# Norm joints of a four-layer transformer kernel: column sums moved into the last tile, a new order on VectorE and GpSimd, and 14 unread products on TensorE

### Which function is being tuned?

```python
for l in range(DEPTH):                                   # first_block; second_block has the same frame
    h = rms_norm(x, mix_norm_pre[l]) * (1.0 + sc_m) + sh_m
    y = hybrid_mixer(h, ...)
    x = x + g_m * rms_norm(y, mix_norm_post[l])
    h = rms_norm(x, ffn_norm_pre[l]) * (1.0 + sc_f) + sh_f
    y = swiglu(h, w_gate_up[l], w_down[l])
    x = x + g_f * rms_norm(y, ffn_norm_post[l])

def rms_norm(x, w):
    return x * lax.rsqrt(jnp.mean(x * x, axis=-1, keepdims=True) + EPS) * w
```

### What was edited?

The one-column products over `acc`, `gain_sum` and `cross_sum` are issued ahead of the last chunk of the last weight tile (`first_columns`), where the joint issued them behind the last product. The last product `x*y` is made by VectorE from the PSUM bank and not from the `y` that ScalarE writes; ScalarE writes that `y` later (`last_output`). The cross sums are completed ahead of the first `spread`, and the mean of the new `x` is worked out while the spread runs. GpSimd now multiplies tiles 3, 6 and 7 and starts with tile 3; VectorE multiplies 0, 1, 2, 4 and 5, and reads the norm from `m.acc` in SBUF for all but tile 0. In each joint with a next input TensorE also makes 3, 4 and 7 products of the unit matrix (`beat`) into a bank that nothing reads.

```diff
@@ -285,6 +285,9 @@
             sp.dma_start(dst[at:at + 32], src[at + 32:at + 64]).then_inc(sem, 16)
             sp.dma_start(dst[at + 32:at + 64], src[at:at + 32]).then_inc(sem, 16)
 
+    def column(pe, dst, src, tb, w, start=False, stop=False):
+        return pe.matmul(dst, src[:, tb * P:(tb + 1) * P], w, start=start, stop=stop)
+
     OUT_SEMS = ("square_ready", "square_used", "y_ready", "cross_ready", "cross_used", "weights_set")
 
     def product_out(sems, t0, per, chunks, xh, xl, gain, gain_ready, ahead, hidden=None, after_start=None,
@@ -300,6 +303,16 @@
 
         def square(nb):
             return m.sq[:, 1, :] if nb == KD - 1 else ps[4 + nb % 2][:]
+
+        def first_columns(pe):
+            pe.wait_ge(cross_used if carry else square_used, KD - 1)
+            for tb in range(NT):
+                column(pe, ps[4][:, 2 * tb:2 * tb + 1], m.acc, tb, ones[:, 0:1], start=(tb == 0))
+            if carry:
+                for tb in range(NT):
+                    column(pe, ps[4][:, 2 * tb + 1:2 * tb + 2], gain_sum, tb, ones[:, 0:1])
+                for tb in range(NT):
+                    column(pe, ps[1][:, tb:tb + 1], cross_sum, tb, ones[:, 0:1], start=(tb == 0))
 
         def sync(sp):
             s.loads(sp, t0 + RING, n + (RING if ahead else 0))
@@ -338,6 +351,8 @@
                                       start=(c0 + c == 0), stop=(c0 + c == chunks - 1))
                     if c == 3:
                         last.then_inc(s.slot_done[0], 1)
+                    if t == n - 1 and c == s.width(t) // P - 2:
+                        first_columns(pe)
                 last.then_inc(s.slot_done[1], 1)
 
         def scalar(act):
@@ -358,14 +373,20 @@
                     s.done(act, t)
                     if nb == KD - 1:
                         act.activation(square(nb), ps[banks[nb % 2]][:], ACT.Square).then_inc(square_ready, 1)
-                    act.activation(m.y[:, nb, :], ps[banks[nb % 2]][:], ACT.Identity, scale=gain[:, nb:nb + 1])\
-                       .then_inc(y_ready, 1)
+                    if nb < KD - 1 or not carry:
+                        act.activation(m.y[:, nb, :], ps[banks[nb % 2]][:], ACT.Identity, scale=gain[:, nb:nb + 1])\
+                           .then_inc(y_ready, 1)
                     if nb < KD - 1:
                         if nb >= 2:
                             act.wait_ge(square_used, nb - 1)
                         act.activation(square(nb), ps[banks[nb % 2]][:], ACT.Square).then_inc(square_ready, 1)
             if ahead:
                 s.head(act, n + 1, 1)
+
+        def last_output(act):
+            act.wait_ge(cross_ready, KD)
+            act.activation(m.y[:, KD - 1, :], ps[banks[(KD - 1) % 2]][:], ACT.Identity, scale=gain[:, KD - 1:KD])\
+               .then_inc(y_ready, 1)
 
         def vector(dve):
             if carry:
@@ -375,12 +396,15 @@
                 dve.tensor_copy(last_gain[:, 1:2], gain_sq[:, KD - 1:KD]).then_inc(weights_set, 1)
             for nb in range(KD):
                 last = nb == KD - 1
-                if carry:
+                if carry and last:
+                    dve.wait_ge(square_ready, KD)
+                    dve.scalar_tensor_tensor(m.sq[:, 0, :], ps[banks[nb % 2]][:], gain[:, nb:nb + 1], m.x[:, nb, :],
+                                             ALU.mult, ALU.mult).then_inc(cross_ready, 1)
+                elif carry:
                     dve.wait_ge(y_ready, nb + 1)
                     if nb:
                         dve.wait_ge(cross_used, nb)
-                    dst = m.sq[:, 0, :] if last else ps[0][:]
-                    dve.tensor_tensor(dst, m.x[:, nb, :], m.y[:, nb, :], ALU.mult).then_inc(cross_ready, 1)
+                    dve.tensor_tensor(ps[0][:], m.x[:, nb, :], m.y[:, nb, :], ALU.mult).then_inc(cross_ready, 1)
                 if last:
                     break
                 dve.wait_ge(square_ready, nb + 1)
@@ -403,7 +427,9 @@
                     else:
                         ins = dve.tensor_copy(cross_sum, ps[0][:])
                     ins.then_inc(cross_used, 1)
-        return Stage(sync, gpsimd, tensor, scalar, vector)
+        stage = Stage(sync, gpsimd, tensor, scalar, vector)
+        stage.last_output = last_output
+        return stage
 
     START_SEMS = ("square_ready", "square_used", "xroot_ready", "xdiag_ready", "xinv_ready", "scaled_ready",
                   "h_head_ready", "h_ready", "order")
@@ -488,7 +514,7 @@
     J_SEMS = ("sum_ready", "root_ready", "col_ready", "inv_ready", "inv_copied", "mean_ready", "added_ready", "multiplied", "x_ready",
               "scaled_ready", "h_head_ready", "h_ready", "order")
 
-    def junction(sems, product, pre, cols=None):
+    def junction(sems, product, pre, last_output, cols=None):
 
 
 
@@ -497,11 +523,11 @@
         (sum_ready, root_ready, col_ready, inv_ready, inv_copied, mean_ready, added_ready, multiplied, x_ready,
          scaled_ready, head_ready, h_ready, order) = sems
         square_ready, square_used, y_ready, cross_ready, cross_used, _ = product
-        cross_sum, gain_sum = m.tmp[:, 0, :], m.tmp[:, 1, :]
         pairs = ps[4][:, 0:2 * NT].rearrange("p (b c) -> p b c", c=2)
         y_sum, z_sum, cross4 = pairs[:, :, 0], pairs[:, :, 1], ps[1][:, 0:NT]
 
-        OWN = 5
+        OWN = [0, 1, 2, 4, 5]
+        SHARED = [3, 6, 7]
 
         def gpsimd(pool):
             def multiply(k):
@@ -509,62 +535,58 @@
                 pool.tensor_tensor(m.y[:, k, :], m.y[:, k, :], m.acc[:], ALU.mult).then_inc(multiplied, 1)
 
             def update(k):
-                if k < OWN:
-                    pool.wait_ge(added_ready, k + 1)
+                if k in OWN:
+                    pool.wait_ge(added_ready, OWN.index(k) + 1)
                 else:
-                    pool.wait_ge(multiplied, k - OWN + 1)
+                    pool.wait_ge(multiplied, SHARED.index(k) + 1)
                 pool.tensor_tensor(m.x[:, k, :], m.x[:, k, :], m.y[:, k, :], ALU.add).then_inc(x_ready, 1)
 
+            pool.wait_ge(inv_copied, 1)
+            multiply(3)
             pool.wait_ge(x_ready, 1)
-            pool.wait_ge(inv_copied, 1)
-            pool.wait_ge(col_ready, 2)
             update(1)
             update(2)
-            multiply(5)
             update(3)
             multiply(6)
             update(4)
             update(5)
+            update(6)
             multiply(7)
-            update(6)
             update(7)
 
         def tensor(pe):
-            def column(dst, src, tb, w, start=False, stop=False):
-                return pe.matmul(dst, src[:, tb * P:(tb + 1) * P], w, start=start, stop=stop)
-
-            pe.wait_ge(cross_used if pre else square_used, KD - 1)
-            for tb in range(NT):
-                column(ps[4][:, 2 * tb:2 * tb + 1], m.acc, tb, ones[:, 0:1], start=(tb == 0))
-            if pre:
-                for tb in range(NT):
-                    column(ps[4][:, 2 * tb + 1:2 * tb + 2], gain_sum, tb, ones[:, 0:1])
+            def beat(n):
+                for _ in range(n if pre else 0):
+                    pe.matmul(ps[2][:, 0:P], ident, ident, start=True, stop=True)
+
+            beat(3)
             pe.wait_ge(square_ready, KD)
             w_ = last_gain if pre else last_gain[:, 0:1]
             for tb in range(NT):
-                ins = column(ps[4][:, 2 * tb:2 * tb + (2 if pre else 1)], m.sq[:, 1, :], tb, w_, stop=(tb == NT - 1))
+                ins = column(pe, ps[4][:, 2 * tb:2 * tb + (2 if pre else 1)], m.sq[:, 1, :], tb, w_, stop=(tb == NT - 1))
             ins.then_inc(sum_ready, 1)
             if pre:
+                pe.wait_ge(cross_ready, KD)
                 for tb in range(NT):
-                    column(ps[1][:, tb:tb + 1], cross_sum, tb, ones[:, 0:1], start=(tb == 0))
+                    ins = column(pe, ps[1][:, tb:tb + 1], m.sq[:, 0, :], tb, ones[:, 0:1], stop=(tb == NT - 1))
+                ins.then_inc(sum_ready, 1)
             pe.wait_ge(col_ready, 1)
             spread(pe, ps[5], inv4).then_inc(inv_ready, 1)
             if pre:
-                pe.wait_ge(cross_ready, KD)
-                for tb in range(NT):
-                    ins = column(ps[1][:, tb:tb + 1], m.sq[:, 0, :], tb, ones[:, 0:1], stop=(tb == NT - 1))
-                ins.then_inc(sum_ready, 1)
+                beat(4)
                 pe.wait_ge(col_ready, 2)
                 spread(pe, ps[4], xinv4).then_inc(inv_ready, 1)
+                beat(7)
 
         def scalar(act):
             act.wait_ge(sum_ready, 1)
             act.activation(root4, y_sum, ACT.Sqrt, bias=m.eps[:, 0:1], scale=1.0 / D).then_inc(root_ready, 1)
             if pre:
+                last_output(act)
+                act.wait_ge(mean_ready, 1)
+                act.activation(xroot4, mean4, ACT.Sqrt, bias=m.eps[:, 0:1], scale=1.0 / D).then_inc(root_ready, 1)
                 act.wait_ge(added_ready, 1)
                 act.activation(m.acc[:], ps[5][:], ACT.Copy).then_inc(inv_copied, 1)
```

(48 more changed lines are left out.)

### What does the profiler show before the change?

One profiled execution on the slowest core, in us unless ns is written; L12 is line 12 of the kernel. 1 busy time (PEld: TensorE's weight loads), 2 busy tenths in 40 slices (PEclk: granted clock), 3 DMA queues, 4 the chain that ended last, 5 costly groups with the idle time before them and its releaser, 6 DMA issues.

```text
span 3139.0 us, 40030 instructions
## 1 busy us (share of the span) xinstructions
PE 3038.9 (97%) x14910; PEld 2422.7 (77%) x14910; DVE 1677.1 (53%) x2917; ACT 1235.8 (39%) x2444; POOL 1394.7 (44%) x1196
## 2 busy tenths in 40 slices
PE   6999899999999999999999999999999999999998
PEld 5677778888776788888867687888887677888886
DVE  7787656623677553223385746554245656565521
ACT  3345432233345432233354534434334545343432
POOL 2331255545432254445542545444464335454443
PEclk9998899998999899999999999999999999999999
DMA  5422346632421122322331122232232211223222
GB/s 219 126 86 100 122 169 245 243 105 77 125 81 41 41 84 95 100 93 89 119 101 41 54 81 81 94 101 96 96 110 90 81 48 61 94 81 101 94 93 75
DMA packets 92977, 316.54 MB, mean 101 GB/s; under 512 B 12016, under 2 KB 12656, under 8 KB 92656
## 3 DMA queue, kind: packets, MB, share of 16 engines
q1 hardware_dynamic: 92784, 313.99, 30.1%
HBM read 301.36 MB, written 2.10 MB: 97 GB/s over the span
## 4 chain that ended last, share of the span: by engine, by line
PE 91%; DVE 5%; ACT 1%; issue 1%; DMA 1%; POOL 0%; SPq 0%; DVEq 0%; ACTq 0%
PE bank L199 24%; PE bank L200 23%; PE bank L201 23%; PE bank L1831 2%; PE bank L1852 2%; PE bank L1885 2%; PE bank L418 1%; PE bank L419 1%; DVE sel L1351 1%; PE bank L422 1%; PE bank L534 1%; PE bank L1118 1%; PE bank L958 1%; DVE small L1350 1%; PE bank L432 1%
## 5 line engine op out<-in xcount | busy, mean ns | idle before, releaser
L182 POOL TENSOR_TENSOR wl<-raw,wh 128x512 fp32r<-128x512 f32 (+1 forms) x952 | 1241.0, 1308 | 1571.8 <-ACT wh L171 1571.1
L171 ACT ACTIVATE wh<-raw 128x512 fp32r<-128x512 f32 (+1 forms) x952 | 587.7, 623 | 1369.9 <-PE bank L201 1273.2
L199 PE MATMUL bank<-hh,wh 128*128 128x512 f32 x2368 | 945.6, 399 | 0.8 <-DVE hl L1516 0.4
L200 PE MATMUL bank<-hl,wh 128*128 128x512 f32 x2368 | 925.2, 391 | 0.0
L201 PE MATMUL bank<-hh,wl 128*128 128x512 f32 x2368 | 924.9, 391 | 0.0
L199 PEld LDWEIGHTS bank<-hh,wh 128*128 128x128 f32 x2368 | 446.0, 188 | 128.7 <-issue 34.6
L201 PEld LDWEIGHTS bank<-hh,wl 128*128 128x128 f32 x2368 | 446.0, 188 | 95.5
L200 PEld LDWEIGHTS bank<-hl,wh 128*128 128x128 f32 x2368 | 446.3, 188 | 89.2 <-issue 0.5
L201 PE MATMUL bank<-hidh,wl 128*128 128x512 f32 x704 | 273.9, 389 | 0.0
L199 PE MATMUL bank<-hidh,wh 128*128 128x512 f32 x704 | 273.9, 389 | 0.0
L200 PE MATMUL bank<-hidl,wh 128*128 128x512 f32 x704 | 273.9, 389 | 0.0
(11 more groups left out here) (395 smaller groups left out, 4159.9 us busy)
## 6 DMA issues: line engine op xcount, KB each, us to landing
raw<-in_w SPq DMA_DIRECT2D x444, 512.0 KB, 3.4
mod_raw2a<-in_wmod SPq DMA_DIRECT2D x28, 512.0 KB, 4.6
mod_raw2b<-in_wmod SPq DMA_DIRECT2D x28, 512.0 KB, 4.8
mod_raw<-in_wmod SPq DMA_DIRECT2D x24, 512.0 KB, 4.2
raw<-in_w SPq DMA_DIRECT2D x32, 384.0 KB, 3.0
first_mods<-in_wmod SPq DMA_DIRECT2D x16, 512.0 KB, 13.8
tmp<-rawb SPq DMA_DIRECT2D x72, 64.0 KB, 2.4
turn<-sine SPq DMA_DIRECT2D x56, 64.0 KB, 2.0
```

Source lines behind the costliest of these rows:

```text
L171: act.activation(self.m.wh[:, t % 2, w_], self.m.raw[:, t % RING, w_], ACT.Copy)\
L182: pool.tensor_tensor(self.m.wl[:, t % 2, w_], self.m.raw[:, t % RING, w_], self.m.wh[:, t % 2, w_].bitcast(F32), ALU.subtract)\
L199: pe.matmul(out, wh, xh, start=start, stop=False)
L200: pe.matmul(out, wh, xl, start=False, stop=False)
```

### What were the times without the change?

| | |
|---|---|
| time, median of 3 | 3138.99 us |
| span of the profiled execution | 3139.0 us |
| TensorE (PE) busy | 3038.9 us, 97% |
| VectorE (DVE) busy | 1677.1 us, 53% |
| GpSimd (POOL) busy | 1394.7 us, 44% |
| ScalarE (ACT) busy | 1235.8 us, 39% |
| chain that ended last | PE 91%, DVE 5%, ACT 1%, issue 1%, DMA 1% |

### What did the forecast say?

TensorE was taken to bound the kernel and to wait at seven joints. From 3139 us, 0.9 to 1.7 us of delay left at each joint, 6 to 12 us in all, gave 3146 us, range 3122 to 3156.

### Faster or slower?

The edit cost 0.62% of the run time.

The changed kernel took 3158.85 us (median of 20 runs, 3155.21 to 3168.12) against 3143.95 us of the kernel before (20 runs, 3129.86 to 3158.22; the three runs known ahead of the prediction are among them): a ratio of 1.0062, 95% interval 1.0049 to 1.0076. It is slower, as the forecast of 3146 us had it, and lies above the range that was given with it.

What follows compares the result with a forecast made beforehand.

Steps and rivals of the forecast that it cites:

- VectorE and GpSimd take exclusive turns; four products put among GpSimd's ten operations: At each joint with a next input, VectorE's four 0.6 us products with two SBUF operands delay the last x by up to 2.4 us.
- Of this delay only 0.9 to 1.7 us are left in a joint, since TensorE ran 1.7 us behind VectorE's last input: TensorE's lag of some 1.7 us absorbs part of the delay; the rest, times seven joints, adds 6 to 12 us.
- The columns ahead of the last product bring the first spread 1.9 us later: Three one-column groups end the last product 2.7 us later; only about 0.8 us was on the path before.
- The earlier mean gives that back: In the first joint, the second spread and GpSimd's start stay near 395.5 despite the first spread coming about 1.9 us later.
- The unit products hold the clock, but late inputs make that useless: Full clock at the next stage's start would remove some 2.6 us of TensorE a joint, but TensorE only waits instead.
- The other side, 3122 to 3128 us, if the engines overlapped better: With better overlap and the clock held, TensorE gains 1.5 to 2.4 us a joint; faster by over 0.3% had chance 0.34.

### Why was the prediction right about the cause and too low about the time?

The main cause of the slowdown is one operand. VectorE reads the spread norm from its copy in SBUF where it read it from PSUM, so that four products in each joint have both inputs in SBUF, while GpSimd reads two tiles from SBUF too. The engines then take turns: VectorE's three products in a row went from 1.85 to 4.04 us, two of them from 0.68 to 1.75 us each, and GpSimd's multiply from a median of 1288 to 1736 ns. Shown from both sides: with this operand alone put into the kernel before, the time rose by a ratio of 1.0056 (1.0038 to 1.0073), nearly all of the change's 1.0062 (1.0049 to 1.0076); taken out of the changed kernel alone, the ratio fell to 1.0026 (1.0006 to 1.0045), and the seven joints together gave back 15.75 us, where they had lost 15.6. Of the 15.75, 2.0 us lie ahead of the first spread, where the operand plays no part and only TensorE's clock differed; behind it the operand was worth 13.75 us here and 14.0 us in the kernel before, 2.0 us a joint. All other parts of the change come to nothing together: with the norm from PSUM the joints sum to 178.66 us, and to 178.81 before the change.

The Trainium skill states this as a rule, on the page "SBUF — State Buffer", section "Who interferes with whom": a VectorE instruction with two SBUF inputs contends with a GpSimd instruction that reads SBUF, and one with at most one SBUF input does not. The trace agrees: with two SBUF inputs, two of the four products in each joint took 1743 to 1771 ns beside GpSimd's reads, and the one that started just ahead of them 692 to 694 ns; with one input in PSUM all took 676 to 689 ns.

Point by point:

- *VectorE and GpSimd take exclusive turns; four products put among GpSimd's ten operations.* Right, read from one row: the product x*y took 1321 ns beside a working GpSimd and 693 ns beside an idle one. Each joint lost 2.0 us to it (13.75 to 14.0 by seven), near the 2.4 us that the prediction allowed at most.
- *Of this delay only 0.9 to 1.7 us are left in a joint, since TensorE ran 1.7 us behind VectorE's last input.* This is the step that failed. The prediction set the delay at the last update of x, where TensorE had some slack (and 1.7 from its 2.4 leaves 0.7, so that these two figures do not give the 0.9 to 1.7). But three of the four products stand ahead of the first input that VectorE makes, and there TensorE waits for nothing else. In the second joint the norm from SBUF moved the first product of the next stage from 12.22 to 14.35 us into the joint (counted from where only the last chunk of the stage before is left), and the end of its first two weight tiles from 24.96 to 27.01: the whole stretch moved by 2.1 us and nothing was absorbed. Over seven joints, from the first spread on, the first products moved by 14.3 us and the ends by 13.75. With 2.0 us a joint for this term the sum would have been some 14 us, or 3153 us from the 3139 that it started from. Those 3139 us were the median of three runs, and twenty runs of the same kernel have 3143.95: about 5 us of the 12.9 by which 3158.85 lies above the forecast are the base and no step of the argument.
- *The columns ahead of the last product bring the first spread 1.9 us later.* Right where TensorE kept its clock: 1.9 to 2.0 us in joints 3, 4 and 7 (1.0 in joint 2, where the kernel before had itself lost it). In joints 1, 5 and 6 it came 3.2 to 4.3 us later, since the granted clock fell to half by the time the sums were made (0.52 in joint 1, where the eight sums of the last squares took 1.71 us and not 1.05). The prediction had no term for this. With the columns put back behind the last product, and three unit products left out there, the joints gained 4.5 us in all and the ratio was 1.0036 (1.0016 to 1.0056), not clearly apart from the change's 1.0062.
- *The earlier mean gives that back.* Right. With the norm from PSUM and everything else changed, the first product of the next stage came 11.98 to 12.29 us into the joint in the five joints that kept full clock up to the first spread, against 11.78 to 11.92 in the four joints of the kernel before that did.
- *The unit products hold the clock, but late inputs make that useless.* The first half was right: the next stage began with a product of 0.50 us at full clock, and of 0.80 us before. The second was wrong. Without the unit products the changed kernel's ratio was 1.0112 and not 1.0062, and its joints 17.2 us longer in all. The sums and spreads that everything waits for then ran wholly or mostly at half clock in every joint, and 12.0 of the 17.2 us lie there, ahead of the next stage; 5.2 lie in the stage behind.
- *The other side, 3122 to 3128 us, if the engines overlapped better.* They did not. Even with the operand and the columns both undone the kernel was at 1.0014 (0.9998 to 1.0030), not shown to be faster or slower than before.

What stays open: with the norm from PSUM the seven joints sum to what they did before, and the last joint was 1.8 us longer, but the measured ratio of 1.0026 stands for some 8 us (2 to 14). The stretches ahead of the first joint and behind the second differ by some 6 us among the profiled executions, so that a profile of one execution can't say whether more than these 1.8 us is real. Nor do the runs tell in which joint the clock falls: in the changed kernel it fell early in joints 1, 5 and 6, and in joints 4 and 6 with the norm from PSUM, where TensorE has the same work up to the first spread. Which of the 14 unit products hold it in the others wasn't tried.

### What carries over to other kernels?

Before an operand moves from PSUM to SBUF on VectorE, look at what GpSimd does in the same microseconds: in this kernel the products with two SBUF inputs that met GpSimd's reads took 1.75 us in place of 0.68, GpSimd's multiply a third more, and one input in PSUM avoided both. When a delay is found on an off-path engine, ask first whether it stands ahead of the first tile that the main engine waits for; slack behind the last tile does not pay for it. The filler products on TensorE were worth most here where the small products that everything waits for otherwise ran at half clock (12.0 of 17.2 us).

### What did the runs show of the hardware that was not expected?

TensorE can be busy in the records and still lose its clock: in the first joint of the changed kernel it was busy for all 3.20 us from 384.30 to 387.50, 2.7 us of them on one-column products, and the granted clock was 0.52 from 387.50 to 389.08. The one-column products alone don't account for it: in joints 2, 3, 4 and 7 the same work ran and the eight sums behind it took 1.05 us, at full clock. And the turns lengthen GpSimd as well, not VectorE alone: 1736 against 1288 ns, so that neither engine simply has the right of way in this trace.
